# Transposes of the identity in six waits of TensorE, in a kernel of three layers

**Profile.** How to read it: one execution, slowest core, us unless ns; L and a number is a source line. 1 busy time by engine, 2 the same in 40 slices (tenths; PEclk the granted TensorE clock), 3 DMA queues, 4 the chain that set the end, 5 groups by cost and what they waited for, 6 DMA issues and landing times.

```text
span 1945.8 us, 35153 instructions
## 1 busy us (share of the span) xinstructions
PE 1849.9 (95%) x13112; PEld 1704.0 (88%) x13112; DVE 1110.3 (57%) x1575; ACT 894.3 (46%) x1347; POOL 151.2 (8%) x177
## 2 busy tenths in 40 slices
PE   6899999989999997999999996999999999999997
PEld 5799998779889775999999886999999999988885
DVE  5556665545665655665555555566666666644444
ACT  5454554444445444454343445444544454433333
POOL 1001110000011000000000000010000000033322
PEclk9899999989999998999999998999999999999999
DMA  6455555635454454456555454666666666655553
GB/s 210 142 154 154 151 155 173 193 99 173 141 152 141 137 161 146 130 154 185 155 148 159 144 184 129 191 191 193 193 193 194 194 193 190 193 185 188 191 188 117
DMA packets 234789, 324.24 MB, mean 167 GB/s; under 512 B 12272, under 2 KB 170116, under 8 KB 234080
## 3 DMA queue, kind: packets, MB, share of 16 engines
q1 hardware_dynamic: 233296, 317.63, 53.0%
q0 software_dynamic: 1136, 4.58, 0.7%
q10 hardware_dynamic: 288, 1.09, 0.1%
HBM read 321.14 MB, written 2.11 MB: 166 GB/s over the span
## 4 chain that ended last, share of the span: by engine, by line
PE 90%; DVE 4%; ACT 3%; issue 2%; DMA 1%; POOL 0%; ACTq 0%; DVEq 0%
PE bank L472 16%; PE bank L474 16%; PE bank L473 16%; PE bank L480 7%; PE bank L482 7%; PE bank L481 7%; PE bank L507 3%; PE bank L1024 3%; PE bank L1026 3%; PE bank L1025 3%; PE scores L507 3%; PE bank L510 1%; PE scores L1026 1%; PE scores L1025 1%; PE scores L1024 1%
## 5 line engine op out<-in xcount | busy, mean ns | idle before, releaser
L1481 DVE TENSOR_TENSOR w_low<-raw,w_high 128x1024 fp32r<-128x1024 f32 x603 | 739.7, 1230 | 708.2 <-ACT w_high L1048 707.5
L1048 ACT CAST w_high<-raw 128x1024 fp32r<-128x1024 f32 x603 | 630.8, 1050 | 781.9 <-PE bank L474 422.1
L472 PE MATMUL bank<-hT_high,w_high 128*128 128x256 f32 x2672 | 749.5, 281 | 9.6 <-DVE sum_squares L1824 3.9
L474 PE MATMUL bank<-hT_high,w_low 128*128 128x256 f32 x2672 | 742.4, 278 | 0.0
L473 PE MATMUL bank<-hT_low,w_high 128*128 128x256 f32 x2672 | 742.2, 278 | 0.0
L472 PEld LDWEIGHTS bank<-hT_high,w_high 128*128 128x128 f32 x2672 | 504.2, 189 | 14.3 <-issue 13.7
L473 PEld LDWEIGHTS bank<-hT_low,w_high 128*128 128x128 f32 x2672 | 504.4, 189 | 1.1 <-issue 1.0
L474 PEld LDWEIGHTS bank<-hT_high,w_low 128*128 128x128 f32 x2672 | 504.0, 189 | 0.0
L480 PE MATMUL bank<-w_high,yT_high 128*128 128x512 f32 x384 | 153.4, 399 | 2.1 <-POOL yT_low L2099 2.1
L482 PE MATMUL bank<-w_high,yT_low 128*128 128x512 f32 x384 | 151.9, 396 | 0.0
L481 PE MATMUL bank<-w_low,yT_high 128*128 128x512 f32 x384 | 151.8, 395 | 0.0
(11 more groups left out here) (270 smaller groups left out, 1968.1 us busy)
## 6 DMA issues: line engine op xcount, KB each, us to landing
raw<-in_w_up SPq DMA_DIRECT2D x176, 512.0 KB, 3.5
raw<-in_w_in SPq DMA_DIRECT2D x88, 512.0 KB, 3.7
raw<-in_w_down SPq DMA_DIRECT2D x88, 512.0 KB, 4.4
raw<-in_w_swa SPq DMA_DIRECT2D x72, 512.0 KB, 3.7
raw<-in_w_c SPq DMA_DIRECT2D x50, 512.0 KB, 3.8
raw<-in_w_mlao SPq DMA_DIRECT2D x32, 512.0 KB, 4.2
raw<-in_w_swao SPq DMA_DIRECT2D x32, 512.0 KB, 4.2
raw<-in_w_out SPq DMA_DIRECT2D x32, 512.0 KB, 3.7
```

The costliest lines, as they stand in the source:

```text
L472: nc.tensor.matmul(to, h, act_h[:, chunk, :], start=first, stop=False, skip_group_check=True)
L474: return nc.tensor.matmul(to, l, act_h[:, chunk, :], start=False, stop=last, skip_group_check=True)
L1048: nc.scalar.copy(whi(tile, i, n), raw[s][:, :]).then_inc(high_made, 1)
L1481: v.tensor_tensor(wlo(tile, i, n), raw[s][:, :], whi(tile, i, n).bitcast(F32), ALU.subtract).then_inc(low_made, 1)
```

**Timings so far.**

- time, median of 3: 1946.12 us (1945.59 to 1946.55)
- the profiled execution: 1948.01 us, span 1945.8 us
- mean granted TensorE clock: 0.981
- PE busy: 1849.9 us (95%)
- DVE, ACT busy: 1110.3 us (57%), 894.3 us (46%)
- chain that ended last: PE 90%, DVE 4%, ACT 3%
- PE idle at the start, until `vector_rows` land: 15.9 us
- PE idle from the six transposes of the vector rows to the first of `nx`: 2.42 us
- GpSimd's first read of the constants: at 9.44 us
- PE idle before the `nx` transposes of the SWA layer: 5.90 us
- PE idle before `k_swa_rot`: 1.58 us
- PE idle before the `nx` transposes of the mix layer, of the FFN: 13.08 us, 12.21 us
- PE idle after these, until VectorE has ended its banks: 3.89 us, 2.49 us

**Reference program.**

```python
for i in range(DEPTH):
    h = rmsnorm(x, layer_norm[i])
    ...
    if i % N_MIXERS == 0:
        y, gate = mla_mixer(h, positions, mla_w_in[j], ...)
        w_out = mla_w_out[j]
    else:
        y, gate = swa_mixer(h, positions, swa_w_in[j], swa_sinks[j])
        w_out = swa_w_out[j]
    x = x + (y * jax.nn.silu(gate)) @ w_out
x = rmsnorm(x, final_norm)

h = rms_norm(x, ln_mix_pre[l])
proj = h @ w_in[l]
...
mixed = jnp.concatenate([attn, ssm], axis=-1) @ w_out[l]
x = x + rms_norm(mixed, ln_mix_post[l])
h = rms_norm(x, ln_ffn_pre[l])
u = causal_depthwise_conv(h @ w_ffn_up[l], ffn_conv_w[l], ffn_conv_b[l])
gate, up = jnp.split(u, [FFN_HIDDEN], axis=-1)
f = (jax.nn.gelu(gate, approximate=True) * up) @ w_ffn_down[l]
x = x + rms_norm(f, ln_ffn_post[l])
```

**Change tried.** TensorE runs transposes of the constant identity into bank 7, which nothing reads, at six places: 32 after the constants have come, 44, 105 and 95 before the `nx` transposes of the second, third and fourth layer, 16 before the wait for `k_swa_rot`, and 26 before the wait for the placed keys.

```diff
+            def keep_busy(n):
+
+                for _ in range(n):
+                    flip(banks[7][:, 0:P], ident)
...
             pe.wait_ge(consts_in, 16)
+            keep_busy(32)
             pe.wait_ge(rows_in_act, 16 * (N_ROWS // 2))
...
             last_groups(T_MLAO, GROUPS_OUT[0])
+            keep_busy(44)
             transpose_rows(1)
...
             f32mm(banks[2], cst[:, C_RSWA:C_RSWA + P], kraw[:, :, :]).then_inc(sw["k_rot"], 1)
+            keep_busy(16)
             after(pe, sw["k_rope"], 1)
             for g in range(SWA_KV):
                 last = f32mm(banks[g][:, 0:SEQ], cst[:, C_DUP + (g % 2) * P:C_DUP + (g % 2 + 1) * P], krot[:, g // 2, :])
             last.then_inc(sw["k_dup"], 1)
+            keep_busy(26)
             after(pe, sw["kz0"], 1)
...
             last_groups(T_SWAO, GROUPS_OUT[1])
+            keep_busy(105)
             transpose_rows(2)
...
             last_groups(T_OUT, GROUPS_OUT[2])
+            keep_busy(95)
             transpose_rows(3)
```

**Effect.** Run time stayed within half a per cent, down by 0.24%.

| | before | after |
|---|---|---|
| time, median | 1946.24 us (1944.84 to 1948.16, 10 runs) | 1941.59 us (1939.70 to 1943.64, 10 runs) |
| ratio | | 0.9976, 95% interval 0.9967 to 0.9986 |
| the profiled execution | 1948.01 us, span 1945.8 us | 1941.27 us, span 1939.0 us |
| mean granted TensorE clock | 0.981 | 0.989 |
| PE busy | 1849.9 us | 1875.8 us |

The kernel became 4.65 us faster. The two profiled executions differ by more, 6.8 us.

A forecast was written before the change was run, and what follows sets the result against it. The prediction took TensorE's chain to bound the kernel, waiting for the norm at the seams and then running at half clock. Its terms, 2.2 + 1.8 + 1.6 + 1.2 - 0.4 = 6.4 us, gave 1939.7 us, range 1937.0 to 1943.2.

The forecast's parts named there:

- Transposes of the sliding-window layer: SWA layer, 32 transposes behind the norm wait: from 5.94 to about 3.6 us, 2.2 us saved.
- Key duplication: SWA layer: 3.64 us at a clock of 0.54 goes to full clock, 1.8 us saved.
- First 16 projection matmuls: SWA layer: 3.34 us at a clock of 0.50 is halved at full clock, 1.6 us saved.
- Start: First layer's slow transposes, 6.16 us: up to 2.5 us could go, 1.2 expected, as 2.4 us idle may lower the clock.
- Mix and FFN layers: First matmul waits for VectorE's banks; faster transposes only lengthen the idle stretch to about 5 us: perhaps 0.4 us lost.
- The way to a slower kernel: 44, 105, 95 and 26 fillers overrun by 3.7, 9.8, 8.5, 2.5 us: about 1970 us; chance of slower 0.04.

**Why the prediction was right in its sum, and wrong at the start.**

The main cause of the measured gain is three waits of TensorE in the sliding-window layer. Without fillers TensorE idled there and did the work behind the wait at half of its 2.4 GHz; with them it did that work at full clock, and that work was on the path. With the fillers of this layer alone the kernel took 1940.49 us against 1946.10 before; with only the other three it took 1947.16 us, no gain. The stage from the last addition ahead of this layer to its query rotation took 68.5 to 68.7 us in the four traces with these fillers and 74.2 and 74.6 us in the two without. With all six fillers the kernel took 1941.59 us against 1946.24, a gain of 4.65 us, where 1939.7 us and a gain of 6.4 had been forecast.

Point by point:

- **Transposes of the sliding-window layer, forecast 2.2 us.** Right, slightly low: 5.94 us at a clock of 0.57 became 3.47 us at 1.00, 2.5 us. The reading of the banks by VectorE did not hold the projection: its first matmul followed the last transpose at once.
- **Key duplication, forecast 1.8 us.** Right: 3.64 us became 1.83 us.
- **First 16 projection matmuls, forecast 1.6 us.** Right: 3.34 us became 1.82 us, 1.5 us. The stage that holds these three steps became 5.7 us shorter in the traces, where 5.6 had been forecast.
- **Start, forecast 1.2 us. This is the step that failed.** The forecast took half of what the slow transposes of the first layer could give back, in case the clock stayed up through an idle stretch of 2.4 us. No gain shows. In the trace the first projection matmul started at 25.82 us, before at 25.92, and the wait for the norm of the MLA ranks ended at 87.39 us, before at 87.47; in a kernel with no fillers at the start that first matmul came at 24.52 us, earlier than in two of the three traces with the 32 and nothing more there. So this point moves by over 1 us with the landing of rows and weights (the rows came at 14.26 us in that kernel, at 15.90 before), and no run isolates the 32. They did bring the clock up, and after the 2.49 us of idle behind them it was down again. The forecast also never set the 32 against their own wait: at the slow rate that it had read there, 0.19 us each, they take 6.1 us (measured: 6.29), and the six transposes of the vector rows then stood behind them, from 15.2 to 16.4 us in four traces, where without fillers they began at 14.3 and 15.9 us as soon as their rows had landed. And the term was mis-sized even for the case that the clock stays up: with 20 more fillers in that idle stretch the transposes took 3.52 us, and the kernel 1941.74 us, no less than with the full change. TensorE then waited 1.96 us for VectorE, which had itself waited for those six transposes and made three low tiles first, and TensorE lost in a slow stretch behind that wait what it had won. The forecast named the transposes' slow rate and never asked what the first matmul behind them waits for, though it did so for the two later layers.
- **Mix and FFN layers, forecast a loss of 0.4 us.** Right in kind. The 105 and 95 fillers made the transposes there fast (16 in 1.94 us), and since the projection's first matmul waits for VectorE's last bank, the idle stretch behind them grew from 3.9 and 2.5 us to 5.3 us each. The mix stage became longer, by 0.6 us with the full change and by 0.2 to 0.5 us in two more traces with these fillers (47.69, 47.30 and 47.59 us against 47.09 and 47.10 without): before, the first matmuls still ran at full clock for 0.8 us and the low level came after; now it stood from the first. The FFN stage did not change (505.7 and 505.6 us), as all its first 16 matmuls had been slow already. That the last wait is the one to fill is shown by 44 more fillers behind these transposes: the stages became 2.1 and 1.6 us shorter, the kernel 1937.35 us.
- **The way to a slower kernel, by fillers at half clock that overrun their waits.** In the later layers it did not come: the 44, 105 and 95 fillers, which began right behind dense matmuls, kept 0.11 us each and left 1.1, 1.6 and 1.8 us of their waits; the 16 and 26 kept it too. At the start it came in small: there the fillers took 0.20 us each, and the transposes of the vector rows stood behind them.

Without the start the forecast's terms sum to 5.2 us, as the traces' stages do (5.7 less 0.6 and with 0.1 at the FFN). The medians differ by 4.65 us. The remaining half a microsecond is not settled; it is less than what single executions of one kernel differ by, 3.3 to 3.9 us in ten runs of either.

The two profiled executions differ by 6.8 us, which would have made the gain look half again as large. 1.5 us of it stand in a stretch at 87 us that the change does not touch: the same matmuls ran at half clock for 6.14 us before and 2.95 us after. In six traces of six kernels the stretch had only these two lengths, three times each. The Trainium skill, in "TensorE: Matmul & The Clock Gate", section "What's actually happening", says that the activity window behind the clock is free-running and does not restart with the kernel. By that rule the two lengths are the same code met at two phases, and these rows agree with it, without showing that it is the cause. No run here shows the window itself.

The same page, section "HAM oscillation — how this bites in real kernels", describes a kernel whose bursts each begin slow because a wait lets the clock fall in between. The trace agrees at the mix layer: a wait of 5.32 us, and then 4.64 us at a clock of 0.50.

**What to carry to other kernels.**

Fillers pay through the matmuls that run right behind the filled wait, and only where these are on the path. So find for each seam the wait that releases TensorE's own critical work and fill that one; filling an earlier wait makes off-path work fast and lengthens the idle stretch that counts. The mean granted clock does not measure it: with all six groups of fillers it was 0.988 to 0.991, with the three of the sliding-window layer alone 0.984 to 0.986, and the latter kernel was not the slower one; with the other three alone it was 0.984 to 0.988, above the 0.978 to 0.983 before, and nothing was gained. Set fillers against their wait at the rate at which they will run: at the start of a kernel the slow one. Compare two traces stage by stage before a gain is credited, because the slow stretch after one and the same wait differed here by 1.5 us of time with nothing changed there.

**What the runs showed of the hardware that was not expected.**

- The slow stretch after the same wait, in unchanged code, was either 13 matmuls (2.9 us) or 28 (6.1 us) long in six traces, and nothing between.
- Among the steps of the sliding-window layer two of the six traces had a slow stretch (a clock of 0.83 over 10 us in one) where the other four kept 1.00; it cost 1.4 to 1.6 us (304.5 and 304.6 us for the stage against 303.0 to 303.1). One of the two kernels had fillers in that layer, the other had none.
- 32-bit transposes of 128x128 kept the clock at 1.00 like dense matmuls, at 0.109 us each, through 11.6 us (105 of them, 756.30 to 767.90 us) with nothing else on the engine.
- At the start the clock stood at 0.50 after 2.49 us of idle, and in the run with 20 more fillers it fell 1.3 us after an idle stretch of 1.96 us. It did not fall in 1.63 and 1.84 us of idle between the 105 and 95 fillers and the transposes behind them.
- At the start of the kernel before, the granted clock reads 1.00 over 19.76 to 25.92 us while transposes took 0.19 us each; the rate, not that reading, told the level there.
